# Front of a conformer-retention step: squares summed on VectorE, more idle products, head 1's first key block loaded ahead of the tables

### What does this kernel compute?

```python
def _rmsnorm(x, g):
    xf = x.astype(jnp.float32)
    y = xf * lax.rsqrt(jnp.mean(xf * xf, axis=-1, keepdims=True) + EPS)
    return (y * g.astype(jnp.float32)).astype(x.dtype)
...
h = _rmsnorm(x, norm1_g) * (1.0 + sc1) + sh1          # sh1, sc1 from SiLU(cond) @ w_mod
u, q, k, v, rg, bg = jnp.split(h @ w_in, split_idx, axis=-1)
...
q = _rope_2d(q); k = _rope_2d(k)                      # latent tokens
scores = jnp.einsum("bihd,bjhd->bhij", qc, kc) * dmat # dmat: powers of a learned decay
```

### What does the change do?

The eight squared blocks are all squared in full on ScalarE and all added on VectorE; TensorE then makes nine products of one column (one for each 128 tokens) where it made three times nine. The idle products ahead of them go from 16 to 30. In the ring's order, head 1's first key unit moves from behind the first two query units, the tables `dist` and `rope` and two modulation units to a place ahead of them all. ScalarE copies head 0's keys ahead of the decay tables, and VectorE makes the decay mask after the rotations of keys and queries.

```diff
@@ stream_units
         if it[0] == "K01":
-            units += [("K", 0, 0)] + PAIRS[0] + [("K", 0, 1)] + [u for pair in PAIRS[1:] for u in pair]
+            units += [("K", 0, 0)] + PAIRS[0] + [("K", 0, 1)] + [u for pair in PAIRS[1:] for u in pair] + [("K", 1, 0)]
...
-        elif it[0] in ("K", "MB"):
+        elif it[0] in ("K", "MB") and it not in units:
             units.append(it)
@@ ScalarE
                     act.wait_ge(ld_x[k], 16)
-                    n = T if k < KB - 1 else T // 2
-                    act.activation(sq[:, k, 0:n], xT[:, k, 0:n], ACT.Square).then_inc(sq_ok, 1)
+                    act.activation(sq[:, k, :], xT[:, k, :], ACT.Square).then_inc(sq_ok, 1)
...
                     if it[0] == "K01":
+                        copy_k(0, 0)
+                        copy_k(0, 1)
                         act.wait_ge(dk, 16)
                         act.activation(kdec[:, :], v(V_KP, 1), ACT.Exp, scale=lgt[:, 7, 8:9]).then_inc(dka, 1)
                         act.wait_ge(ld_dist, 16)
                         decays(0)
-                        copy_k(0, 0)
-                        copy_k(0, 1)
@@ VectorE
-                for k in range(1, KB - 2):
+                for k in range(1, KB):
                     dve.wait_ge(sq_ok, k + 1)
                     if k > 1:
                         dve.wait_ge(sqs_ok, k - 1)
                     dve.tensor_tensor(sq[:, 0, :], sq[:, 0, :], sq[:, k, :], ALU.add).then_inc(sqs_ok, 1)
-                dve.wait_ge(ld_x[KB - 1], 16)
-                x_half = xT[:, KB - 1, T // 2:]
-                dve.tensor_tensor(sq[:, KB - 1, T // 2:], x_half, x_half, ALU.mult).then_inc(sqh_ok, 1)
...
                     if it[0] == "K01":
-                        dve.wait_ge(ld_dist, 16)
-                        decay_mask(0)
                         dve.wait_ge(ld_rope, 16)
                         rotate_k0(0)
                     elif it[0] == "Q":
                         if it[1] == 0:
                             rotate_k1(0)
                         rotate_q(it[1])
+                        if it[1] == 0:
+                            dve.wait_ge(ld_dist, 16)
+                            decay_mask(0)
@@ TensorE
                 pe.wait_ge(ld_x[3], 16)
-                keep_warm(16)
-
-                for k, ok, n in ((0, sqs_ok, KB - 3), (KB - 2, sq_ok, KB - 1), (KB - 1, sq_ok, KB)):
-                    pe.wait_ge(ok, n)
-                    if k == KB - 1:
-                        pe.wait_ge(sqh_ok, 1)
-                    for t in range(TT):
-                        mm = pe.matmul(ps[:, 5, t:t + 1], sq[:, k, t * P:(t + 1) * P], ones_d[:, 0:1],
-                                       start=(k == 0 and t == 0), stop=(k == KB - 1 and t == TT - 1))
+                keep_warm(30)
+
+                pe.wait_ge(sqs_ok, KB - 1)
+                for t in range(TT):
+                    mm = pe.matmul(ps[:, 5, t:t + 1], sq[:, 0, t * P:(t + 1) * P], ones_d[:, 0:1], start=True, stop=True)
                 mm.then_inc(rcol_full, 1)
```

More of the change, by code:

```diff
@@ L343, in step_kernel @@
         dk, dkm, dka, kdec_ok = S("dk"), S("dkm"), S("dka"), S("kdec_ok")
-        sq_ok, sqh_ok, sqs_ok, r_sqrt = [S(n) for n in ("sq_ok", "sqh_ok", "sqs_ok", "r_sqrt")]
+        sq_ok, sqs_ok, r_sqrt = [S(n) for n in ("sq_ok", "sqs_ok", "r_sqrt")]
         rrow_full, rrow_ok = S("rrow_full"), S("rrow_ok")
```

### What does the profiler show before the change?

One profiled execution on the slowest core, in us unless ns is written; L12 is line 12 of the kernel. 1 busy time (PEld: TensorE's weight loads), 2 busy tenths in 40 slices (PEclk: granted clock), 3 DMA queues, 4 the chain that ended last, 5 costly groups with the idle time before them and its releaser, 6 DMA issues.

```text
span 623.1 us, 10328 instructions; the slowest of 8 cores (610.2 to 623.1 us)
## 1 busy us (share of the span) xinstructions
PE 586.4 (94%) x4298; PEld 563.0 (90%) x4298; DVE 410.6 (66%) x757; ACT 188.9 (30%) x292; POOL 61.1 (10%) x45
## 2 busy tenths in 40 slices
PE   0989989999999999999999999788999999999996
PEld 0868889999999999988899999788897999999996
DVE  4356679868543959999997537566653155668674
ACT  5366653131200531000201238000022311165552
POOL 0000031211202800000007140000000000000000
PEclk9869999999999999999999999999999799999999
DMA  8977945344049899700057898999997489999931
GB/s 243 331 229 211 306 162 155 116 139 163 19 120 285 243 334 315 210 33 1 1 192 256 290 309 277 279 324 333 315 335 238 147 300 320 332 319 341 308 131 39
DMA packets 37919, 140.21 MB, mean 225 GB/s; under 512 B 4208, under 2 KB 4336, under 8 KB 37616
## 3 DMA queue, kind: packets, MB, share of 16 engines
q1 hardware_dynamic: 37872, 139.54, 70.1%
HBM read 138.41 MB, written 1.11 MB: 224 GB/s over the span
## 4 chain that ended last, share of the span: by engine, by line
PE 84%; DMA 11%; ACT 2%; DVE 1%; issue 1%; SPq 1%; DVEq 0%; ACTq 0%
PE ps L1256 39%; PE ps L1248 12%; DMA ring<-w_shared 9%; PE ps L1500 7%; PE ps L1387 7%; PE ps L1502 3%; PE ps L1351 2%; PE ps L1412 2%; DMA xT<-x_t 2%; PE ps L1227 2%; PE ps L1313 2%; PE ps L1293 1%; PE ps L1183 1%; PE ps L1207 1%; PE ps L1234 1%; PE ps L1299 1%
## 5 line engine op out<-in xcount | busy, mean ns | idle before, releaser
L1256 PE MATMUL ps<-hown,ring 128*128 128x144 f32 (+1 forms) x896 | 118.3, 293 | 0.0
L1256 PEld LDWEIGHTS ps<-hown,ring 128*128 128x128 f32 x896 | 116.9, 190 | 0.0
L984 DVE SCALAR_TENSOR_TENSOR conv<-glu,vec,conv 128x192 f32<-128x192 f32 x240 | 81.8, 416 | 0.0
L1256 PEld LDWEIGHTS ps<-h,ring 128*128 128x128 f32 x512 | 65.8, 196 | 3.7 <-issue 2.0
L1256 PE MATMUL ps<-h,ring 128*128 128x144 f32 x512 | 67.4, 295 | 1.5 <-ACT h L688 1.3
L1500 PE MATMUL ps<-hidp,m2hi 128*128 128x288 f32 x256 | 63.4, 341 | 0.9 <-issue 0.9
L745 DVE SCALAR_TENSOR_TENSOR macc<-ring,cond,macc 128x1024 f32<-128x1024 f32 x42 | 51.9, 1280 | 15.8 <-DMA ring<-w_shared 15.6
L1502 PE MATMUL ps<-hidp,m2lo 128*128 128x144 f32 x248 | 57.0, 230 | 0.0
L1500 PEld LDWEIGHTS ps<-hidp,m2hi 128*128 128x128 f32 x256 | 47.8, 189 | 1.1 <-issue 1.1
L729 DVE TENSOR_TENSOR m2lo<-ring,m2hi 128x1024 fp32r<-128x1024 f32 x32 | 37.9, 1222 | 16.0 <-ACT m2hi L521 16.0
L1502 PEld LDWEIGHTS ps<-hidp,m2lo 128*128 128x128 f32 x248 | 47.5, 192 | 0.0
(11 more groups left out here) (228 smaller groups left out, 962.6 us busy)
## 6 DMA issues: line engine op xcount, KB each, us to landing
ring<-w_shared SPq DMA_DIRECT2D x232, 512.0 KB, 7.7
xT<-x_t SPq DMA_DIRECT2D x8, 576.0 KB, 12.0
xraw<-x_rows SPq DMA_DIRECT2D x8, 512.0 KB, 8.9
ring<-w_mine SPq DMA_DIRECT2D x6, 512.0 KB, 5.2
dist<-dist_t SPq DMA_DIRECT2D x1, 2080.0 KB, 14.0
rope<-rope_t SPq DMA_DIRECT2D x1, 1024.0 KB, 17.0
xo<-x_own SPq DMA_DIRECT2D x1, 576.0 KB, 8.3
y_t<-outb SPq DMA_DIRECT2D x2, 288.0 KB, 2.1
```

Source lines behind the costliest of these rows:

```text
L984: dve.scalar_tensor_tensor(grid(conv[:, k, :]), src, w, grid(conv[:, k, :]), ALU.mult, ALU.add).then_inc(cv, 1)
L1256: mm = pe.matmul(out, slot(u)[:, k, :], rhs(k), start=(first and k == 0), stop=(last and k == KB - 1))
```

### How long did it take before?

| | |
|---|---|
| median of 3 runs | 627.91 us |
| the profiled execution: time | 624.84 us |
| its span, slowest core | 623.1 us |
| spans of the 8 cores | 610.2 to 623.1 us |
| TensorE busy (matmul) | 586.4 us, 94% |
| VectorE, ScalarE, GpSimd busy | 410.6, 188.9, 61.1 us |
| TensorE's share of the chain that ended last | 84% |
| 16 DMA engines, data | 140.21 MB, mean 225 GB/s |
| first key product (L1227) starts | 39.16 us |
| one block of `first_k` from 50 us on | about 4.8 us |

### What did the forecast say?

TensorE was taken to set the pace almost from the first key product, and a chain of loading, squaring, adding, summing and root ahead of it. Gains of 1.4 + 2.4 + 2.2 = 6.0 us gave 622 us, range 617 to 627.

### Faster or slower?

The kernel now needs 1.3% less time.

| | before | after |
|---|---|---|
| median, first timing | 627.53 us | 618.83 us |
| ratio, first timing | | 0.9873 [0.9845, 0.99] |
| median, timed again with the experiments | 624.38 us | 620.04 us |
| ratio, timed again | | 0.9929 [0.9904, 0.9955] |
| profiled execution: time | 624.84 us | 619.23 us |

The kernel became 0.7% to 1.3% faster. The two timings don't agree on the size: their intervals don't overlap. Some executions fall in a slower state, in which the cores of one die run at a lower clock; the ratios leave those out and the medians don't, so a ratio is not quite the quotient of the medians above it. The two profiled executions are 5.6 us apart, and 4.5 us of that lies ahead of head 1's key products.

The account below looks back on a forecast made before the run.

Parts of the forecast that it names:

- The sums: TensorE's channel sums ahead of the first key product: nine one-column products instead of 27 end at about 27.6 us, 1.4 us gained.
- the forecast overshoot of 0.6 us: Ahead of the sums: thirty idle products last until 25.3 us, past the last add at 24.7, and so release the sums.
- the two prices forecast: TensorE's nine one-column products in the sums, priced at 0.23 to 0.29 us each.
- The clock: Sums to first key product: full columns until 25.3 us keep most transposes and first pair sums at high clock, 2 to 3 us.
- the three terms: Gains from the sums, the clock and head 1's key wait: 1.4 + 2.4 + 2.2 = 6.0 us.
- The second dip: A second fall of TensorE's clock, in the first key products, expected to stay; no size given.
- The wait ahead of head 1's keys: TensorE stood 2.20 us while ScalarE made decay tables before copying keys; early load and copy remove all 2.2 us.
- The way to no gain: Clock falls later instead, over two more steps of the first key product, each 4.8 us longer; ends near 631 us.

### Why the prediction held, and which of its terms did not

The main cause of the gain is the fewer one-column products on TensorE, nine in place of 27, with the adding done by VectorE while the tokens still land. With the new order of loads and copies and 16 idle products (matmuls of ones, made only to keep TensorE busy) in both, going from 27 products to nine took the kernel from 623.76 to 621.31 us (ratios to the kernel before 0.9981 and 0.9944, 2.3 us). The new order alone gave 1.2 us (0.9981, with an interval that reaches 1.0002). The new sums together with thirty idle products, in the old order, gave 2.9 us (0.9953). What the 14 more idle products add is not settled: 1 us by the second timing of the changed kernel, which is not clear of noise, and 4 by the first. Making 27 products again in the changed kernel brought 627.54 us, slower than before the change (ratio 1.0033). The whole was 0.9873 in the first timing and 0.9929 when timed again.

- **The forecast as a whole**, 622 us with a range of 617 to 627, held: the time was 618.83 us. It forecast 6.0 us less; by the ratios 8.0 us were gained at first and 4.4 when it was timed again. The two profiles account for 4.5 us ahead of head 1's keys on the slowest core (84.67 to 80.14 us). Behind that the rest of the kernel took 538.4 and 537.3 us; a second profile of the changed kernel had 538.7 there, so this 1.1 us is scatter. Why the first timing showed more stays open.
- **The sums, forecast at 1.4 us, gave more.** On the slowest core they ended at 26.8 us in place of 28.9, 2.1 us; over eight cores the mean is 2.5 us, and 1.7 in the second profile. The term was too small because all thirty idle products were priced at 0.36 us, the mean of the 16 before. Only the first of them are that dear. The windows of the slowest core, before at 16:18 and 18:20, then after at 22:24, show 11, 17 and 20 recorded instructions, two to a product, in 2 us:

```profile
16.00:18.00 2.00, 2.00 (x11) 2.00 (x11) 1.32 (x2) 1.16 (x1) 0.00 (x0) 1.00 1.03 313
18.00:20.00 2.00, 2.00 (x17) 2.00 (x16) 1.30 (x2) 1.16 (x1) 0.00 (x0) 1.00 0.95 325
...
22.00:24.00 2.00, 2.00 (x20) 2.00 (x19) 1.82 (x2) 1.16 (x1) 0.00 (x0) 1.00 1.02 352
```

  So a product costs 0.36 us at first and 0.20 us later, and thirty took 9.29 us, 0.31 each. They ended at 24.3 us, ahead of the last add at 24.6, so the adds released the sums, and the forecast overshoot of 0.6 us didn't exist on that core; on five of the eight cores the idle products did end last, without a gap behind them. The nine thin products took 2.17 us at full clock, 0.24 us each, near the lower of the two prices forecast.
- **The clock, forecast at 2 to 3 us between the sums and the first key product, failed.** This is the step that was wrong: that full columns up to the sums would keep most of the transposes and the first pair sums at the high level. They took 4.18 and 1.94 us before and after on the slowest core, with a granted clock of 0.50 from 28 to 32 us both times (1.2 GHz of 2.4). From the end of the sums to the first key product it took 10.2 us in both; over eight cores the mean went from 9.5 to 9.2 us, 0.3 us. The size was right for a core whose clock holds: there the stretch took 7.4 us, with transposes of 2.25 us, but that was one core of eight in one of the two profiles of the changed kernel and none in the other. The change did put the fall off and shorten it (mean time at half clock up to 60 us from about 12 to 5.5 and 6.8 us; 9.8 with nine thin products and 16 idle ones), but mostly out of the sums: before, the clock had fallen already within the 27 products, at about 25 us, and not behind them, as the forecast had it.
- **The errors did not cancel.** On the slowest core the three terms measured 2.1, 0 and 2.2 us, 4.3 in place of 6.0. The total lies in the range because the range was 5 us wide on either side; that the first timing came out 2 us beyond the forecast gain, with one term missing, is luck or scatter and nothing that the terms explain.
- **The second dip, forecast to stay, stayed.** It was on three of eight cores before and on two after, and each time on the slowest one, where head 0's key products took 37.0 and 37.1 us against some 34.1 on cores without it.
- **The wait ahead of head 1's keys, forecast at 2.2 us, went from the trace in full** (2.20 us to none on the slowest core; mean of eight 1.1 us), and no wait for the later masks shows in the time behind it. In the time of the kernel the order alone was worth only 1.2 us, about the mean and not the largest. The copy of the keys ahead of the decay tables is enough to remove it: with the load put back to its late place and the copies left early the kernel took 618.58 us against 624.38 before (ratio 0.9906), ScalarE waited 3.27 us for the unit, and TensorE for nothing on the slowest core. Whether the early load alone would do as well was not run. The cause had been a chain of a late unit and then a table load and three exponentials, 3.6 us, ahead of the copy. The Trainium skill, page "ScalarE activation tables: per-element evaluation and per-set limits", section "What a function is on this engine", puts two functions of different sets one table load of 1283 ns apart; the trace agrees with 1.28 us.
- **The way to no gain**, a clock that falls later over two more key blocks, did not come: no kernel here had more than one such stretch in head 0's keys, and it cost 2.9 us.

### What carries over to other kernels?

Products of one column are not cheap, and here TensorE's clock fell in them or in the transposes behind them on 62 of 64 profiled cores: when another engine that is nearly idle can do the same adding while data still lands, let it, and leave TensorE one set. Where an engine has several things to do ahead of the next product, put in its queue first what that product needs and the tables behind it. Price more of the same instruction by its later ones, and not by a mean that holds the slow first ones. And don't book a clock gain for sparse work from dense work ahead of it: read the clock behind the dense stretch first, on every core.

### What did the runs show of the hardware?

Eight executions were profiled, and in each the slowest core was one whose clock fell a second time in head 0's key products, on two to four cores of eight, costing about 2.9 us (37.0 against 34.1 us), with the same program on all of them. Its sign stands ahead of it: on all 22 cores that had this second fall in full the first pair sums, some 5 us earlier, had taken 1.65 us or more, which is mostly half clock, and on the 42 others 1.50 us or less (1.07 us at full clock; one of these cores had a second fall of half the length). A first fall that lasts through the pair sums thus goes with a second one; why stays open. The time of a kernel on eight cores is that of the least lucky one, and a dip on two cores in place of three left the slowest core as it was. The Trainium skill, "TensorE: Matmul & The Clock Gate", section "Part 1: The HAM clock gate", calls the number of slow matmuls at the start run-variable for one and the same kernel. The traces agree in that the time at half clock differs for one program: from 0 to 17.1 us between 14 and 90 us on the eight cores of one execution of the changed kernel, and up to 20.5 us in the other kernels.

The same one-column product of float32 took 0.24 us at the full clock (2.17 us for nine) and about 0.41 to 0.44 us when the clock had fallen (7.3 us for 18; 4.00 us for nine). It is no cheaper than one of 128 columns: in a stream at full clock both are recorded with 20 instructions in 2 us, 0.20 us a product.

The first idle products ran at the slow pace (0.36 us each, weight loads of 333 ns against 192 ns later) while the granted clock of these windows reads 1.00. Ahead of the first fall the durations say more than that column.

A wait can also cost more than its length: on one core of the kernel before, TensorE stood for 2.72 us ahead of head 1's keys, its clock fell meanwhile, and the next products took 1.33 us for three in place of 0.79, with a granted clock of 0.50.
